# Half of a decoder layer's input projections as seven-product pairs ahead of attention, and the block choice moved into the head

**Profiler page.** One profiled execution on the slowest core, in us unless ns is written; L12 is line 12 of the kernel. 1 busy time (PEld: TensorE's weight loads), 2 busy tenths in 40 slices (PEclk: granted clock), 3 DMA queues, 4 the chain that ended last, 5 costly groups with the idle time before them and its releaser, 6 DMA issues.

```text
span 1598.7 us, 26201 instructions; the slowest of 8 cores (1583.9 to 1598.7 us)
## 1 busy us (share of the span) xinstructions
PE 1559.9 (98%) x9128; PEld 833.8 (52%) x9128; DVE 930.7 (58%) x1695; ACT 483.4 (30%) x870; POOL 118.1 (7%) x227
## 2 busy tenths in 40 slices
PE   7999989999999899999999999999999999999997
PEld 3444567666666466655555544444444444444443
DVE  2875674444554255555555445776565566665388
ACT  2210122222223267766666522221111111111000
POOL 3100000000000000000000010001111111110000
PEclk9999999999999999999999999999999999999999
DMA  9997947999886945566665264244454445557722
GB/s 135 178 171 196 197 89 116 150 157 130 147 144 184 216 127 130 151 167 157 164 166 115 41 106 66 42 90 80 85 87 80 80 79 81 88 90 231 261 106 106
DMA packets 81071, 207.28 MB, mean 130 GB/s; under 512 B 9904, under 2 KB 41392, under 8 KB 74416
## 3 DMA queue, kind: packets, MB, share of 16 engines
q0 software_dynamic: 32112, 110.18, 44.0%
q1 hardware_dynamic: 42304, 89.14, 17.8%
q10 hardware_dynamic: 6528, 6.29, 1.4%
HBM read 283.77 MB, written 40.37 MB: 203 GB/s over the span
## 4 chain that ended last, share of the span: by engine, by line
PE 92%; DMA 3%; DVE 2%; issue 1%; another core or an unknown queue 1%; ACT 0%; POOL 0%; SPq 0%; DVEq 0%; ACTq 0%; POOLq 0%
PE ps L667 20%; PE ps L911 18%; PE ps L950 10%; PE ps L744 8%; PE ps L747 8%; PE ps L959 6%; PE ps L807 4%; PE ps L785 4%; PE ps L643 3%; PE ps L651 3%; PE ps L633 2%; PE ps L705 2%; PE ps L625 1%; DMA R_Y<-xc 1%; DMA R_MG<-wBvg 1%
## 5 line engine op out<-in xcount | busy, mean ns | idle before, releaser
L667 PE MATMUL ps<-R_XT,R_P 128*128 128x512 bf16 x1440 | 366.3, 380 | 0.6 <-ACT R_P L1011 0.6
L667 PEld LDWEIGHTS ps<-R_XT,R_P 128*128 128x128 bf16 x1440 | 137.9, 98 | 129.1 <-issue 0.9
L1092 ACT ACTIVATE R_P<-ps 128x512 bf16<-128x512 f32 (+2 forms) x320 | 169.0, 557 | 34.4 <-PE ps L785 26.1
L911 PE MATMUL ps<-R_XT,R_P 128*128 128x512 bf16 x768 | 169.8, 379 | 0.3 <-issue 0.3
L950 PE MATMUL ps<-R_Y,R_P 128*128 128x512 bf16 x736 | 162.6, 379 | 0.0
L1469 DVE TENSOR_TENSOR R_P<-R_P 128x512 bf16<-128x512 bf16 (+2 forms) x336 | 114.0, 371 | 36.0 <-ACT R_P L1092 29.6
L911 PE MATMUL ps<-R_P 128*128 128x512 bf16 x576 | 128.6, 379 | 0.4 <-ACT R_MG L1011 0.4
L911 PEld LDWEIGHTS ps<-R_XT,R_P 128*128 128x128 bf16 x768 | 75.1, 98 | 91.1 <-issue 0.8
L807 PEld LDWEIGHTS ps<-R_MG,R_P 128*128 128x128 bf16 x1152 | 89.9, 99 | 61.9 <-issue 7.3
L807 PE MATMUL ps<-R_MG,R_P 128*128 128x129 bf16 x1152 | 115.7, 221 | 4.1 <-DMA R_MG<-v_scr 4.1
L950 PEld LDWEIGHTS ps<-R_Y,R_P 128*128 128x128 bf16 x736 | 72.0, 98 | 86.8
(11 more groups left out here) (196 smaller groups left out, 2084.4 us busy)
## 6 DMA issues: line engine op xcount, KB each, us to landing
R_P<-wA POOLq DMA_DIRECT2D x94, 512.0 KB, 7.0
R_P<-wbr POOLq DMA_DIRECT2D x46, 256.0 KB, 5.7
R_MG<-v_scr SPq DMA_DIRECT2D x8, 1056.0 KB, 13.3
wo_scr<-wo POOLq DMA_DIRECT2D x16, 512.0 KB, 10.7
R_MG<-kT_scr SPq DMA_DIRECT2D x8, 1024.0 KB, 12.9
v_scr<-R_P SPq DMA_DIRECT2D x12, 528.0 KB, 8.1
R_Y<-xc POOLq DMA_DIRECT2D x3, 2048.0 KB, 19.9
R_P<-xc POOLq DMA_DIRECT2D x3, 2048.0 KB, 22.2
```

The source lines that it names most:

```text
L667: i = h.matmul(PS[bank_of[name]][:, :], lhsT=ws[sl][:, kc, :], rhs=xT[:, kc, half * 512:(half + 1) * 512], start=kc == 0, stop=kc == 15)
L911: i = h.matmul(PS[bank][:, :], lhsT=gw[n % 2][:, w, kc, :], rhs=moving[:, kc, :], start=kc == 0 and m not in (3, 4, 5), stop=kc == 7, skip ...
L1092: h.activation(out=pT[k % NP][:, 0:w], in_=PS[banks.of("s", hd, ui)][:, 0:w], func=AF.Exp, scale=SCALE_A).then_inc(act_exp.handle, act_exp ...
```

**Timings so far.**

| what | value |
|---|---|
| time, median of 3 (lowest to highest) | 1600.74 us (1600.26 to 1602.49) |
| profiled execution, span of the slowest core | 1598.7 us |
| TensorE busy | 1559.9 us, 98% |
| VectorE busy | 930.7 us, 58% |
| ScalarE busy | 483.4 us, 30% |
| L667, projection matmuls of 128x512 | x1440, 366.3 us busy |
| weight chunk `R_P<-wA`, 512 KB | x94, 7.0 us median from issue to landing |
| granted TensorE clock, mean, cores | 0.990 to 0.995 |

**Reference program.**

```python
q_a, k_a, v_a, z_a, u_g, v_g, z_g, q_c, z_c, g_logit = jnp.split(x @ w_in, split_at, axis=-1)
y_a = _moba_attention(q_a, k_a, v_a) * silu(z_a)        # 8 heads of 128; own block + 3 best past blocks of 256 keys
y_g = gelu(u_g) * (tril(w_s) @ layer_norm(gelu(v_g)) + b_s) * silu(z_g)   # chunks of 128 positions, 8 channel groups
y_c = _memory_attention(q_c, mem @ w_mem_k, mem @ w_mem_v) * silu(z_c)    # 4 heads of 256, 256 memory tokens
g = sigmoid(g_logit)                                    # three gates of width 2048
merged = g[0] * (y_a @ w_branch_attn) + g[1] * (y_g @ w_branch_sgu) + g[2] * (y_c @ w_branch_mem)
out = layer_norm(alpha * x + merged @ w_out)
```

**Patch.** 26 chunks (q of heads 0 and 1, all zg, u and z) are worked out as 13 pairs ahead of attention. A pair is two chunks by two halves of positions in seven products of 8 matmuls, 56 instead of 64. The sums of x are formed at the end of the K and V stage, stored to DRAM and read back for the gates. The eight mixes go into the pairs behind their `u`. The other chunks fill the heads, two a head; nothing stands between heads, six chunks are left for the memory stage, and the next head's block choice is made at tiles 15 to 23. The last two V groups of the K and V stage move behind the last K groups.

In VectorE's order `mixed(g, half)` has the steps b (adds the bias and empties the mix's bank), u and y; `pair_w` has two, w and s1-w; `sum_pw` has four, the weight sums of the next pair; `pair_direct` has two, b-w and c+s, of which the second waits for ScalarE's tile 12; `pair_summed` has two, 22 and 11. ScalarE's `pair_summed` passes tiles 22 and 11 of the pair before through Gelu or Silu. The weights of a pair have two buffers from pair 2 on, and the normed v comes back where the weights of pair 0 lay.

```diff
-TURN_1, TURN_0, BLOCKS = 8, 20, 28
+TURN_1, TURN_0 = 8, 20
+BLOCKS, TURN_SEL = 15, 23
+UZ = lambda g: (("zg", g), ("u", g))
+ZZ = lambda h: (("z", h), ("z", h + 1))
+PAIRS = [(("q", 0), ("q", 1)), UZ(0), ZZ(0), UZ(1), UZ(2), ZZ(2), UZ(3), UZ(4), ZZ(4), UZ(5), UZ(6), UZ(7), ZZ(6)]
+PAIR_ORDER = (1, 2, 0, 3, 4, 6, 5)
+MIX_IN = {PAIR_OF["u", g] + 1: g for g in range(8)}
+FILL = [(("q", 2), ("qc", 0)), (("q", 3), ("qc", 1)), (("q", 4), ("qc", 2)), (("q", 5), ("qc", 3)),
+        (("q", 6), ("zc", 0)), (("q", 7), ("zc", 1)), (("qc", 4), ("zc", 2)), (("qc", 5), ("zc", 3))]
+LATE_CHUNKS = [("qc", 6), ("qc", 7), ("zc", 4), ("zc", 5), ("zc", 6), ("zc", 7)]
@@ pool_program @@
+            for n in range(len(PAIRS)):
+                if n < 4:
+                    e.wait_ge(pe_s, (29, 33, 35, 35)[n], 6)
...
+                else:
+                    e.wait_ge(pe_p, n - 2, 5)
@@ sp_program @@
+            e.wait_ge(pe_p, 0, 5)
+            h.dma_start(out=R_Y[:, 8192:16384], in_=vn_s).then_inc(st_vn.handle, st_vn.up("back", by=16))
@@ pe_program @@
+            def pair_product(n, m):
+                b0 = 4 * (n % 2)
+                bank, w, moving = [(0, 4, xs_at[0]), (1, 0, xs_at[1]), (2, 3, xs_at[2]), (1, 1, x22), (2, 2, x11), (0, 6, x12p), (3, 5, x21p)][m]
...
+                elif m == 3:
+                    e.wait_ge(act_p, n, "s2")
+                    e.wait_ge(dve_pw, n, 2)
+                elif m == 4:
+                    e.wait_ge(dve_p, n, "w")
+                    e.wait_ge(dve_pw, n, 3)
...
+                else:
+                    e.wait_ge(dve_xp, 1)
+                    e.wait_ge(dve_pw, n, 1)
+                    banks.take(e, (b0 + 3,), ("p", n, "d"), (dve_p, n, "22"))
+                for kc in range(8):
...
+                    i = h.matmul(PS[b0 + bank][:, :], lhsT=pw[n][:, w, kc, :], rhs=moving[:, kc, :], start=kc == 0 and m not in (3, 4, 5), stop=kc == 7, skip_group_check=m in (3, 4, 5))
+                i.then_inc(pe_p.handle, pe_p.up(n, m))
+            for n in range(len(PAIRS)):
+                last = (4 * (n % 2) + 3,)
+                if n in MIX_IN:
+                    e.wait_ge(st_vn, "back")
+                    mix(last, MIX_IN[n], 0)
+                if n == 3:
+                    transpose_sel(last, 0)
+                for m in PAIR_ORDER:
+                    pair_product(n, m)
+                    if m == 3 and n in MIX_IN:
+                        mix(last, MIX_IN[n], 1)
+                    if m == 3 and n == 1:
+                        block_scores(last, 0)
...
-                early, late = (("q", nxt), ("zg", nxt)) if nxt < 8 else (("qc", 0), ("qc", 1))
+                early, late = FILL[hd]
...
+                    if ui == TURN_SEL and nxt < 8:
+                        transpose_sel(SCORES, nxt)
...
-                if nxt < 8:
-                    transpose_sel(SCORES, nxt)
-                    proj(SCORES, "u", nxt, 0)
-                    mix(SCORES, nxt)
-                    proj(SCORES, "u", nxt, 1)
-                    proj(SCORES, "z", nxt, 0)
-                    proj(SCORES, "z", nxt, 1)
...
-            for c in range(2):
-                proj(SIDE, "zc", c, 0)
-                proj(SIDE, "zc", c, 1)
-                if c == 0:
-                    turn_out(SIDE, 7, 1)
+            proj(SIDE, "qc", 6, 0)
+            turn_out(SIDE, 7, 1)
+            proj(SIDE, "qc", 6, 1)
+            side = [(name, c, half) for name, c in LATE_CHUNKS[1:] for half in range(2)]
             for hc in range(4):
-                c = 2 * hc + 2
-                side = [("qc", c), ("qc", c + 1), ("zc", c), ("zc", c + 1)] if hc < 3 else []
                 for half in range(2):
                     for mt in range(2):
                         score_c(hc, half, mt)
-                        if hc < 3:
-                            proj(SIDE, *side[half], mt)
+                        if hc < 3 and side:
+                            proj(SIDE, *side.pop(0))
...
-                for name, c in side[2:]:
-                    proj(SIDE, name, c, 0)
-                    proj(SIDE, name, c, 1)
@@ act_program @@
+            for n in range(len(PAIRS)):
+                b0 = 4 * (n % 2)
+                e.wait_ge(pe_p, n, 1)
...
+                h.copy(out=t_b, in_=PS[b0 + 1][:, :]).then_inc(act_p.handle, act_p.up(n, "s2"))
+                if n:
+                    pair_summed(n - 1)
+                e.wait_ge(pe_p, n, 0)
...
+                h.copy(out=t_a, in_=PS[b0][:, :]).then_inc(act_p.handle, act_p.up(n, "s1"))
+                e.wait_ge(pe_p, n, 3)
+                pair_tile(n, 0, 1, PS[b0 + 1][:, :], "21")
+                e.wait_ge(pe_p, n, 4)
+                pair_tile(n, 1, 0, PS[b0 + 2][:, :], "12")
@@ dve_program @@
+            def pair_w(n):
...
+            def pair_direct(n):     # two steps: b-w; c+s, which waits for ScalarE's tile 12
...
+            def pair_summed(n):     # two steps: 22, 11
...
+            for n in range(len(PAIRS)):
+                if n in MIX_IN:
+                    mixed(MIX_IN[n], 0)
+                if n == 2:
+                    three_best(0)
+                    seen_blocks(0)
+                if n == 3:
+                    turned_sel(0)
+                pair_w(n)
+                if n < LASTP:
+                    sum_pw(n + 1)
+                pair_direct(n)
+                if n == 1:
+                    past_scores(0)
+                if n in MIX_IN:
+                    mixed(MIX_IN[n], 1)
+                pair_summed(n)
```

More of the change, by code:

```diff
@@ L228, in build @@
         merged = R_MG[:, 0:16 * KB].rearrange("p (c t) -> p c t", c=16)
-        ws = [P(60 + 4 * i, 2048).rearrange("p (k n) -> p k n", k=16) for i in range(4)] + [wk_at(0), wk_at(1)]
+        ws = [P(60 + 4 * i, 2048).rearrange("p (k n) -> p k n", k=16) for i in range(4)]
         gv = P(0, 8192, F32).rearrange("p (t c) -> p t c", t=8)
@@ L251, in build @@
         bsb = P(24, 1024, F32)
+        x12p = R_MG[:, 8 * KB + 32 * VW:8 * KB + 32 * VW + 4096].rearrange("p (k t) -> p k t", k=8)
+        x21p = R_MG[:, 4096:8192].rearrange("p (k t) -> p k t", k=8)
+        xs_in = [R_Y[:, 0:4096], R_Y[:, 4096:8192], P(68, 4096)]
+        xs_at = [t.rearrange("p (k t) -> p k t", k=8) for t in xs_in]
+        pw_0, pw_1, pw_odd, pw_even = R_Y[:, 8192:15360], R_Y[:, 17408:24576], P(0, 7168), P(40, 7168)
+        pw = [(pw_0 if n == 0 else pw_1 if n == 1 else (pw_even, pw_odd)[n % 2]).rearrange("p (m k n) -> p m k n", m=7, k=8) for n in range(len(PAIRS))]
         mvt = [P(58 + 0.5 * i, 256) for i in range(2)]
@@ L255, in build @@
         NP = len(pT)
[L256 to L264, removed]
+        gu, szg = [P(28 + 2 * i, 1024) for i in range(2)], [P(32 + 2 * i, 1024) for i in range(2)]
+        sz = lambda hd: Y[:, 16 + hd, :]
+        sm = P(21.5, 128, F32).rearrange("p (t n) -> p t n", t=8)
+        sel = P(22, 128, F32).rearrange("p (t n) -> p t n", t=8)
+        top8 = P(22.5, 64, F32).rearrange("p (t e) -> p t e", t=8)
+        selb, selT = P(22.75, 128), P(23, 128)
+        mtmp, p_ten = P(36, 512, F32), P(38, 512, F32)
+        otok = [P(52 + 6 * i, 512, F32).rearrange("p (t d) -> p t d", t=4) for i in range(2)]
+        qT = [P(56, 1024), P(54, 1024), P(50, 1024)]
         kt_sb = [R_MG[:, i * 4096:(i + 1) * 4096] for i in range(2)]
@@ L268, in build @@
         mvv = P(80, 2048).rearrange("p (t c) -> p t c", t=2)
-        qc = [P(40, 2048).rearrange("p (c t) -> p c t", c=2), R_MG[:, 0:2048].rearrange("p (c t) -> p c t", c=2)]
-        szc = [R_MG[:, 2048 + 2048 * i:4096 + 2048 * i].rearrange("p (c t) -> p c t", c=2) for i in range(2)]
+        qc = [t.rearrange("p (c t) -> p c t", c=2) for t in (P(44, 2048), P(24, 2048), P(40, 2048), R_MG[:, 0:2048])]
+        szc = lambda c: Y[:, 16 + c, :]
         x11, x12, x21, x22 = xT[:, 0:8, 0:512], xT[:, 8:16, 0:512], xT[:, 0:8, 512:1024], xT[:, 8:16, 512:1024]
@@ L291, in build @@
         PIECES = [[slice(w * j, w * j + w) for j in range(2048 // w)] for w in [1024] * 7 + [512]]
-        l_ident, l_tri, l_trilf, l_wst, l_bs, l_memT = [sem("l_" + n) for n in "ident tri trilf wst bs memT".split()]
-        l_past, l_addc, l_lnvg, l_lnvb, l_lng, l_lnb = [sem("l_" + n) for n in "past addc lnvg lnvb lng lnb".split()]
+        l_ident, l_tri, l_bs, l_memT, l_gate, l_lng, l_lnb = [sem("l_" + n) for n in "ident tri bs memT gate lng lnb".split()]
         l_xo = [sem("l_xo%d" % i) for i in range(9)]
@@ L299, in build @@
         l_xc = [sem("l_xc%d" % i) for i in range(2)]
-        l_ws = [sem("l_ws%d" % i) for i in range(4)] + l_wk[0:2]
+        l_ws = [sem("l_ws%d" % i) for i in range(4)]
         l_kt = [sem("l_kt%d" % i) for i in range(2)]
@@ L318, in build @@
         st_out = [sem("st_out%d" % i) for i in range(8)]
[L320 to L324, removed]
+        pe_kv, pe_proj, pe_att, pe_mix, pe_mem, pe_g, pe_br, pe_o, pe_s, pe_p = [sem("pe_" + n) for n in "kv proj att mix mem g br o s p".split()]
```

(182 more changed lines are left out.)

258 lines of the change are left out of this document (131 added, 127 removed).

**Estimate beforehand.** TensorE was taken as the limit where the change acts. Terms -22.5 - 6 (V load and block choice hidden) + 31 + 3 + 4 + 10 + 2 = +21.5 us, taken as +16: 1617 us, range 1587 to 1636.

**Outcome.** Change in run time: +3.5%.

The changed kernel takes 1657.51 us, median of four runs (1653.71 to 1659.79), against 1600.53 us: 1.0353 times the time before, 95% interval 1.0331 to 1.0376. It is slower by 57 us, outside the range. The times of the experiments are medians over the executions in which neither die (four cores each) ran at a lower granted clock and over 1% longer than the other; the run that does not load weights has only two of these, and both are given.

A forecast was written before the change was run, and what follows sets the result against it.

The forecast's parts named there:

- the memory stage: Third head's last two score tiles lack projections; reciprocals, steps and first weight sum idle TensorE 13 us, 10 counted.
- The count of steps up to the wait: Pair with a mix: ScalarE chain to 5.1, w steps to 7.3, weight sums to 10.6, direct steps and bias to 12.7 us.
- 22.5 us for 104 of them: In the 13 pairs: 104 fewer matmuls at 0.216 us each take 22.5 us off TensorE's path.
- the heads: Attention itself, behind the pairs, may lose 2 us.
- a cut for overlap: On the whole sum: some waits will overlap, so +21.5 us was taken as +16.
- the two products behind the wait: End of a pair with a mix: two products after the bias at 12.7 us, ending at 16.2 against 12.6 unhindered.
- the order: Eight pairs with a mix: product 6 waits while VectorE empties the second mix's bank behind other steps; 31 us in all.
- late weights: In the pairs: weights arriving late, 7.0 us landing by the table, cost some 3 us.
- the reload of v: Ahead of pair 2: reading vn back costs some 4 us.
- The block choice of head 0: In the first pair with a mix: the block choice costs 3 us more, within the 31 us.
- The counter-case: VectorE reaches the second mix before product 6; pairs run 12.1 to 12.6 us, only memory stage loses; about 1584 us; faster 0.24.

**Why the prediction was right in direction and wrong in size.**

**Main cause.** The changed kernel is slower because VectorE, which works in a fixed order, empties the bank of the second mix only behind the next pair's weight sums and two direct steps, while TensorE's product 6 needs that bank. This is shown: with the second mix (and in pair 1 the first step of the block choice, which sits in the same bank) moved ahead of these steps and nothing else changed, the kernel took 1608.6 us instead of 1657.5, and on the profiled cores the 13 pairs took 175.0 us instead of 217.4.

**The direction and the mechanism** were forecast: slower, by this wait, and by the memory stage. The count of steps up to the wait came out nearly as forecast: in the pair that starts at 653.36 us, ScalarE's chain ended 5.3 us in (forecast 5.1) and the w steps 7.6 us in (7.3). The matmuls were priced at 0.216 us by the chain and not at the 380 ns of the table, 22.5 us for 104 of them. That they are worth it rests on a sum: with VectorE's order mended, the block choice turned later and the late chunks dealt out otherwise, the time is 1596.5 us, at par with the kernel before, although the pairs and the memory stage still stood 12.6 and 12.3 us above the sums of their matmuls.

**The size.** Forecast were 16 us more than before (1617), measured are 57 (1657.5). Of the 41 us between, the pairs make 18, the heads 8, the memory stage 7 and a cut for overlap 5.5; some 2 are not placed.

**The step that failed** is the last one of the count for a pair, the two products behind the wait: the sum let TensorE go on at full speed, so the low clock stood in it at nothing, and the two took 4.7 to 6.4 us where 3.5 were counted. The prediction had 31 us for the order, 3 for late weights and 4 for the reload of v, 38 together; the pairs lost 56 (217.4 us against 161 for their matmuls). The waits alone came to 39.1 us: 33.9 on the bias step that empties the bank, 3.6 on the block choice, 1.6 on the first w step. The rest is nearly all the clock.

- The clock. The granted clock was 0.82 to 0.91 in the eight pairs with a wait of over 3 us and 1.00 in the others. The last two products of a pair, 16 matmuls, took 4.7 to 6.4 us behind the eight waits of 3.6 to 5.7 us, and 3.45 us behind the one of 2.2 us. Against 3.46 us at full clock that is 15.6 us for the eight, the largest piece of what was missed. The Trainium skill, "TensorE: Matmul & The Clock Gate", section "HAM oscillation — how this bites in real kernels", describes a kernel that pays for the clock's return at every tile because a wait recurs at every tile; the trace agrees, with 15.6 us for eight waits.
- Late weights. With no weights to load for pairs 4 to 12, 27.3 us of waits on the bias step and 3.1 on the block choice remained, 30.4 against the 31 forecast for the order. So the order was priced right and late weights were not: they made 6.6 us of waits instead of 3, and without those loads the kernel took 1647.0 and 1649.4 us, 10.5 and 8.1 us less (it moves less data as well).
- The block choice of head 0. The 3 us forecast for it came out at 3.6, but in pair 1, where it sits in the same bank behind the same direct steps, and not in the first pair with a mix.

That the waits sum up as forecast, 39 against 38, is in part luck: the reload of v, counted at 4 us, cost this core nothing, because pair 1 ran late, and this offset the late weights. With the order mended it cost 5.7 us.

**The heads** lose more than the 2 us forecast. TensorE turns the block choice at tile 23, and VectorE has it ready 1.4 us later in nearly every head: 9.9 us in seven. With the turning at tile 26 that wait was gone and the heads took 254.8 us instead of 260.6.

**The memory stage** was counted at 10 us of idle time, cut from 13. The two waits came out at 5.6 and 7.5, 13.1 together, and the products behind them ran at the low clock again (the first gate product started its 8 matmuls at 1070.10 us and the next work 2.98 us later, where 1.73 is usual). The stage is 19 us above its matmuls, where it was 2 above them before. Dealing the chunks out otherwise gave back 6.5 us only: there are ten half chunks for twelve places, each of the two places without one shows 1.8 us of waiting for VectorE's reciprocal and the steps behind it, and waits of 2.2 and 3.5 us stand in the last head.

**The cut of 5.5 us**, because "some of these waits will overlap", held for one wait only, that for v (4 us counted, none measured on this core). The others lie in a row on TensorE and hide nothing of each other, and behind the long ones comes the low clock, which the sum did not have. The counter-case, pairs unhindered and 1584 us, did not come: even with the order mended the kernel stood at 1608.6 us.

The Trainium skill, "Perfetto Trace Analysis", section "Identifying Performance Opportunities", says that the same gap coming back on the engine that should be full can mean that there is no room for the next tile. The trace agrees as to the gap, eight times in front of the same product; what removed it here was to empty the bank earlier, and another bank was not tried.

**What to carry to other kernels.**

Where one engine serves several chains in a fixed order, place first the step that frees what the busiest engine needs next, and put work for the next round behind it; here that was worth 48.9 us without a single instruction less. When the count of matmuls falls, look at what they were hiding: shorter stretches uncover the other engines' steps, and here waits of 33.9, 9.9 and 13.1 us took back more than the 22.5 us gained. And price a wait of TensorE with what follows it: 33.9 + 3.6 us of waits on that bank cost 15.6 us more at the low clock here.

**What the runs showed of the hardware.**

The low clock behind a wait was not in the forecast's sum. In the pairs, a wait of 2.23 us was followed by 16 matmuls in 3.45 us, as at full clock; a wait of 3.62 us by 16 in 5.07 us; one of 4.25 us, in pair 11, by 16 in 6.40 us. The mean granted clock of these 16 was 1.00, 0.67 and 0.53:

```profile
546.72 5.24 PE L830 MATMUL ps<-R_MG,R_Y 128*128 128x512 bf16 x16 [3.62 <-DVE R_P L1382]
...
718.11 6.57 PE L830 MATMUL ps<-R_MG,R_P 128*128 128x512 bf16 x16 [4.25 <-DVE R_P L1527]
...
735.99 3.61 PE L830 MATMUL ps<-R_MG,R_P 128*128 128x512 bf16 x15 [2.23 <-DVE R_P L1527]
```

The lengths in these rows include the last matmul's full 0.38 us; 5.07, 6.40 and 3.45 are from the start to the start of the next work. At 1.2 GHz, half of full speed, 16 matmuls would take twice 3.46 us, so 5.07 is a mixture of the two levels. The length of the wait does not give the price: another wait of 4.25 us, in pair 7, was followed by 16 matmuls in 5.14 us, and one of 5.47 us, in pair 4, by 16 in 4.74 us.
